# A product-key expert layer: the last 256 tokens as dense products over all experts instead of gathered rows

**Trace summary.** One profiled execution on the slowest core, in us unless ns is written; L12 is line 12 of the kernel. 1 busy time (PEld: TensorE's weight loads), 2 busy tenths in 40 slices (PEclk: granted clock), 3 DMA queues, 4 the chain that ended last, 5 costly groups with the idle time before them and its releaser, 6 DMA issues.

```text
span 3661.3 us, 37255 instructions
## 1 busy us (share of the span) xinstructions
PE 2462.4 (67%) x12120; PEld 1530.5 (42%) x12120; DVE 2183.5 (60%) x5111; ACT 587.5 (16%) x1505; POOL 2239.3 (61%) x2086
## 2 busy tenths in 40 slices
PE   8898993557987877666987877667797740133355
PEld 6685872334744544433645544423463410000010
DVE  5243899876368677644359777655446669744400
ACT  3220421112013201221003311221101010000000
POOL 0000577657546766767656766767756767777774
PEclk9899996777988988877999988867898875556666
DMA  5224899789989999999999999999999999999997
GB/s 174 83 73 156 336 407 350 287 298 365 411 321 342 409 407 385 336 350 367 403 412 375 409 406 390 347 337 393 379 413 379 409 410 410 409 409 409 409 410 317
DMA packets 367625, 1290.23 MB, mean 352 GB/s; under 512 B 39468, under 2 KB 68148, under 8 KB 362308
## 3 DMA queue, kind: packets, MB, share of 16 engines
q0 software_dynamic: 294912, 1073.87, 75.5%
q1 hardware_dynamic: 66760, 201.39, 14.8%
q10 hardware_dynamic: 5760, 12.59, 0.9%
HBM read 1274.72 MB, written 12.98 MB: 352 GB/s over the span
## 4 chain that ended last, share of the span: by engine, by line
DMA 26%; PE 25%; DVE 19%; POOL 13%; issue 12%; DVEq 3%; ACT 2%; SPq 0%; ACTq 0%; POOLq 0%
DMA ring<-in_ev,idxT 11%; PE banks L1491 9%; DVE ring L1164 9%; DMA ring<-in_eu,eidx 8%; POOL ring L765 7%; POOL ring L751 5%; PE banks L1501 5%; PE banks L1480 4%; PE banks L1760 3%; DMA arena<-in_eu,eidx 2%; DMA arena<-in_ev,idxT 2%; POOL arena L765 1%; PE banks L1683 1%; PE banks L1496 1%; PE banks L1541 1%
## 5 line engine op out<-in xcount | busy, mean ns | idle before, releaser
L751 POOL DMA_INDIRECT ring<-in_eu,eidx x938 | 1066.1, 1137 | 901.0 <-DVE eidx L1450 424.3
L765 POOL DMA_INDIRECT ring<-in_ev,idxT x894 | 960.3, 1074 | 396.8 <-issue 249.3
L1164 DVE CUSTOM_DVE_ANT_0 ring<-ring,h_cur 128x1024 f32<-128x1024 f32 x768 | 907.0, 1221 | 159.6 <-DMA ring<-in_eu,eidx 158.3
L1480 PE MATMUL banks<-ring,wide 128*32 128x512 f32 x3576 | 641.2, 799 | 483.8 <-DMA ring<-in_ev,idxT 410.2
L1491 PE MATMUL banks<-arena,wslot 128*128 128x256 f32 (+1 forms) x3248 | 750.9, 390 | 18.1 <-DMA wslot<-in_w_pq 9.5
L1491 PEld LDWEIGHTS banks<-arena,wslot 128*128 128x128 f32 (+1 forms) x3248 | 625.7, 195 | 172.8 <-issue 66.5
L1480 PEld LDWEIGHTS banks<-ring,wide 128*32 128x32 f32 x3576 | 121.2, 131 | 814.2 <-DMA ring<-in_ev,idxT 396.8
L1164 DVE CUSTOM_DVE_ANT_0 ring<-ring,banks 128x1024 f32<-128x1024 f32 x170 | 205.5, 1221 | 109.2 <-DMA ring<-in_eu,eidx 103.0
L1501 PE MATMUL banks<-arena 128*128 128x128 f32 x1408 | 229.9, 326 | 58.9 <-ACT arena L934 42.3
L1501 PEld LDWEIGHTS banks<-arena 128*128 128x128 f32 x1408 | 210.8, 235 | 91.5 <-ACT arena L934 52.6
L1480 PE MATMUL banks<-arena,wide 128*32 128x512 f32 x520 | 145.5, 907 | 109.2 <-DMA ring<-in_ev,idxT 58.6
(11 more groups left out here) (293 smaller groups left out, 2815.6 us busy)
## 6 DMA issues: line engine op xcount, KB each, us to landing
wslot<-in_w_pq SPq DMA_DIRECT2D x64, 576.0 KB, 8.0
wslot<-in_w_mix SPq DMA_DIRECT2D x24, 1536.0 KB, 9.9
wslot<-in_w_qkv SPq DMA_DIRECT2D x48, 512.0 KB, 7.0
wslot<-in_w_fqk SPq DMA_DIRECT2D x32, 512.0 KB, 7.9
wslot<-in_w_out SPq DMA_DIRECT2D x8, 2048.0 KB, 10.4
ring<-in_eu,eidx POOLq DMA_INDIRECT x938, 13.8
ring<-in_ev,idxT POOLq DMA_INDIRECT x894, 12.3
wslot<-in_w_z SPq DMA_DIRECT2D x16, 512.0 KB, 7.3
```

What stands on the lines that cost most here:

```text
L751: pool.indirect_dma_start(out=place(UPOS[k]), out_offset=None, in_=eu, in_offset=bass.IndirectOffsetOnAxis(ap=eidx[:, n % (2 * TT), c // T ...
L765: pool.indirect_dma_start(out=place(VPOS[k]), out_offset=None, in_=ev, in_offset=bass.IndirectOffsetOnAxis(ap=idxT[:, n % (2 * TT), t:t + ...
L1164: dve.tensor_tensor_reduce(out=row, in0=row, in1=h_cur[:, n % 3, :] if n < NT - TT else hp[n % 2], scale=1.0, scalar=0.0, op0=ALU.mult, op ...
L1480: last = pe.matmul(BY[k][32 * j:32 * j + 32, :], wide32[:, at:at + 32], place(VPOS[4 * q + j])[:, k * 512:(k + 1) * 512], start=(m == 0), ...
```

**Starting point.**

- median of 3 runs: 3658.35 us (3651.99 to 3662.47)
- profiled execution: 3663.17 us, span 3661.3 us
- PE / PEld / DVE: 67% / 42% / 60% of the span
- ACT / POOL: 16% / 61%
- DMA: 1290.23 MB, mean 352 GB/s
- gathers (indirect DMAs): 1073.87 MB, 75.5% of the 16 engines' span
- chain that ended last: DMA 26%, PE 25%, DVE 19%, POOL 13%, issue 12%
- mean granted TensorE clock: 0.807

**Reference program.**

```python
def _peer(h, wq, keys, u_tab, v_tab):
    ...
    q = (hf @ wq).reshape(t, PEER_HEADS, 2, PEER_DKEY // 2)
    scores = jnp.einsum('thpd,hpnd->thpn', q, keys).astype(jnp.float32)
    top_s, top_i = lax.top_k(scores, PEER_TOPK)
    cand = top_s[:, :, 0, :, None] + top_s[:, :, 1, None, :]
    cand_idx = top_i[:, :, 0, :, None] * PEER_NKEYS + top_i[:, :, 1, None, :]
    best_s, best_pos = lax.top_k(cand.reshape(t, PEER_HEADS, PEER_TOPK * PEER_TOPK), PEER_TOPK)
    expert = jnp.take_along_axis(cand_idx.reshape(t, PEER_HEADS, PEER_TOPK * PEER_TOPK), best_pos, axis=-1)
    gate = jax.nn.softmax(best_s, axis=-1).astype(h.dtype)
    ...
    def block(args):
        h_blk, e_blk, g_blk = args
        u = jnp.take(u_tab, e_blk, axis=0)
        act = jax.nn.gelu(jnp.einsum('td,tkd->tk', h_blk, u), approximate=False) * g_blk
        vv = jnp.take(v_tab, e_blk, axis=0)
        return jnp.einsum('tk,tkd->td', act, vv)
```

**Modification.** The last block gathers nothing. Its chosen pairs of key indices and its gates are transposed (`gx`). In 16 units `dg` and beside the later `de` units, a 128x32 matrix of gates is built for each token and each quarter of the first key index: one-hot rows of the second index are multiplied on TensorE with one-hot rows of the first that carry the gates. In 64 units `de`, each for two values of the first index (256 experts), the table `u`, transposed on the host, and `v` are streamed by plain DMAs; all 256 tokens are multiplied with all of them, passed through Gelu, multiplied with the gates, and summed in PSUM over all 16,384 experts. `dy` is the residual and the norm of the last block. The gathers of the first three blocks are paced up to unit `de` 26 instead of the last block's first `top`; the ring keeps 18 places and gives up 8 of them late.

```diff
@@ -30,12 +30,19 @@
 MA = (FH // 2) * 2 * TT
 ARENA = 16134
 NR = 18
-NX = 9
+NG = NT - TT
+LAST = NB - 1
+CH = 32
+GT = 8
+EV = 2 * GT
+NS = 8
+LENT = list(range(8, 16))
 NU, NQ = 16, 8
 PHASE = 4
 LAG = 8
 
 SECOND, VSECOND = 160, 64
+ENDS = 26
 NCAND = 2 * TOPK // 2 + (TOPK - 1) * TOPK // 2
 
 
...
@@ -93,13 +100,14 @@
             units += [(k, b + 1, j) for k, j in after[done:upto]]
             done = max(done, upto)
         assert done == len(after)
+    units += [("gx", LAST, 0)] + [("dg", LAST, i) for i in range(T // EV)] + [("de", LAST, p) for p in range(P // 2)] + [("dy", LAST, 0)]
     return units
 
 
 UNITS = order()
 SHARE = {"sm": 1.0, "sv": 7.0, "nrm": 6.0, "conv": 3.5, "z": 5.0, "rT": 1.5, "fqk": 3.5, "fv": 5.0, "prod": 12.0, "lev": 5.0, "wu": 4.0,
          "ws": 3.0, "o": 4.0, "og": 8.0, "att": 2.5, "ato": 1.5, "ot": 4.0, "mix": 9.0, "wo": 6.0, "ln": 9.0,
-         "top": 3.5, "cand": 6.5, "sel": 6.5, "idx": 3.0}
+         "top": 3.5, "cand": 6.5, "sel": 6.5, "idx": 3.0, "gx": 3.0, "dg": 2.4, "de": 3.6, "dy": 0.0}
 
 
 def share(kind, b):
...
@@ -116,8 +124,7 @@
 def pace():
 
     first = UNITS.index(("idx", 0, 0))
-    last = UNITS.index(("idx", NB - 1, 0))
-    alone = UNITS.index(("top", NB - 1, 0))
+    alone = UNITS.index(("de", LAST, ENDS))
     total = sum(share(kind, b) for kind, b, i in UNITS[first + 1:alone])
 
     second = UNITS.index(("att", 1, 0))
...
@@ -139,20 +146,14 @@
             if n < second:
                 want = P + round((SECOND - P) * run / levels)
             else:
-                want = SECOND + round((T * (NB - 1) - SECOND) * (run - levels) / (total - levels))
+                want = SECOND + round((P * NG - SECOND) * (run - levels) / (total - levels))
         dots.append(max(dots[-1], min(want, ready, dots[-1] + 8)))
-    while dots[-1] < P * NT:
-        dots.append(min(P * NT, dots[-1] + 4))
-    dots += [P * NT] * 56
+    assert dots[-1] == P * NG
     opened = next(s for s in range(len(dots)) if dots[s] >= P) + 1
     for s in range(1, len(dots)):
         edge = P * (toks[-1] // P + 1)
-        ready = dots[s] - P - LAG if dots[s] < P * NT else toks[-1] + 4
-        step = 4
-        if alone < s <= last + 1:
-
-            begin = toks[alone]
-            ready, step = begin + round((T * (NB - 1) - begin) * (s - alone) / (last + 1 - alone)), 8
+        ready = dots[s] - P - LAG if dots[s] < P * NG else toks[-1] + 8
+        step = 8 if s > alone else 4
         if s <= second:
             ready = VSECOND * (s - opened) // (second - opened) if s > opened else 0
         elif dots[s] < T:
...
@@ -198,24 +200,24 @@
 
 def slots():
 
-    begin = UNITS.index(("top", NB - 1, 0)) + 1
     at = UPOS + VPOS
-    wide = min([UPOS[k] for k in range(DOTS[begin], P * NT)] + [VPOS[k] for k in range(TOKS[begin], P * NT)])
+    begin = UNITS.index(("dg", LAST, 8))
+    lent = min([UPOS[k] for k in range(DOTS[begin], P * NG)] + [VPOS[k] for k in range(TOKS[begin], P * NG)])
     turns, slot, before, held = list(range(NR)), [], [], {}
     for p in range(len(at)):
-        if p == wide:
-            turns = list(range(NR, NR + NX)) + turns
+        if p == lent:
+            turns = [n for n in turns if n not in LENT]
         n = turns.pop(0)
         turns.append(n)
         slot.append(n)
         before.append(held.get(n))
         held[n] = p
-    return slot, before, wide
+    last = [held[n] for n in LENT]
+    return slot, before, max([U_AT[p] + 1 for p in last if p in U_AT] + [0]), max([V_AT[p] // 4 + 1 for p in last if p in V_AT] + [0])
 
 
 WEIGHED = [s - 1 for s in BEGUN]
-SLOT, BEFORE, WIDE = slots()
-PLACED = UNITS.index(("idx", NB - 1, 0)) + 1
+SLOT, BEFORE, LENT_DOTS, LENT_QUADS = slots()
 
 
 PITEMS = ([("sm", 0)] + [("qkv", c) for c in range(12)] + [("z", q) for q in range(4)]
...
@@ -399,6 +401,17 @@
             (tv, ti, tf, cand, bv, bi, gsum, pos, fab, top1, eq)] * (NB - 1)
         EIDF = [eidf[:, 0:1, :], eidf1]
         assert r.at <= ARENA - 2 * GH * P
+
+
+        fb8 = r.take(TT, SEL)
+        abT = r.take(2, T)
+        gT = r.take(T)
+        iota = r.take(P)
+        hotB = [Region(at).take(GT, P) for at in (0, D * (NS + 1))]
+        hotA = [qp[:, k, :].rearrange("p (a b) -> p a b", a=GT) for k in range(2)]
+        act8 = [Region(after_rows + KB * T + 2 * T + 512 * k).take(2, T) for k in range(2)]
+        G = [wslot[:, :, :].rearrange("p h (a t) -> p (h a) t", t=T),
+             ring[:, LENT[0]:LENT[-1] + 1, :].rearrange("p s (a t) -> p (s a) t", t=T)]
 
         r = Region(after_z)
 
...
@@ -495,12 +514,13 @@
 
         def place(p):
 
-            if SLOT[p] < NR:
-                return ring[:, SLOT[p], :]
-            return arena[:, D * (SLOT[p] - NR + 1):D * (SLOT[p] - NR + 2)]
-
-        hp = [banks[:, 1024 * (1 + k):1024 * (2 + k)] for k in range(2)]
-        assert D * (NX + 1) <= after_rows and 32 % (2 * PHASE) == 0
+            return ring[:, SLOT[p], :]
+
+        def stream(j):
+
+            return arena[:, D * (j % NS + 1):D * (j % NS + 2)]
+
+        assert D * (NS + 2) <= after_rows and 32 % (2 * PHASE) == 0
 
         def weights(name, n):
             half, q, size = home(name, n)
...
@@ -679,6 +699,29 @@
                 if i + 1 < PH:
                     scored(b, i + 1)
 
+            def rows_of(j):
+
+                a = j // 2
+                sp.dma_start(stream(j), ev[a * P:(a + 1) * P, :] if j % 2 else euT[a]).then_inc(s_w[j % NS // 4][j % 4], 16)
+
+            def gx(b, i):
+                sp.wait_ge(s_hTe, TT * NB)
+                sp.wait_ge(s_h1st, 16 * NB)
+                for j in range(NS):
+                    rows_of(j)
+
+            def de(b, p):
+                for k in range(2):
+                    a = 2 * p + k
+                    if 2 * a + NS < 2 * P:
+                        sp.wait_ge(s_ds, DONE + a + 1)
+                        rows_of(2 * a + NS)
+                for k in range(2):
+                    a = 2 * p + k
+                    if 2 * a + NS < 2 * P:
+                        sp.wait_ge(s_dv, DONE + a + 1)
+                        rows_of(2 * a + NS + 1)
+
             fetch_xT(0)
             for item in range(2):
                 fetch(*PITEMS[item])
...
@@ -768,6 +808,10 @@
                 ).then_inc(s_quad[k // 4 % NQ], 16)
 
             for s in range(1, len(DOTS)):
+                if UNITS[s - 1] == ("top", LAST, 0):
+                    pool.wait_ge(g["oT"], TT * NB)
+                    pool.wait_ge(g["S"], TT * NB)
+                    pool.iota(iota, [[1, P]], base=0, channel_multiplier=0, allow_small_or_imprecise_dtypes=True).then_inc(s_iota, 1)
                 us, vs = range(DOTS[s - 1], DOTS[s]), range(TOKS[s - 1], TOKS[s])
                 for i in range(max(len(us), len(vs))):
                     if i < len(us):
...
@@ -1072,21 +1110,71 @@
                     act.wait_ge(s_iT, i + 1)
                     act.activation(idxT[:, i, :], B[5 * i][:, 0:P], ACT.Copy).then_inc(s_ixT, 1)
                     return
+                if b == LAST:
+                    return
                 act.wait_ge(s_iT, b + 2)
                 if b >= 2:
                     act.wait_ge(s_vq, (P // 4) * TT * (b - 1))
                 act.activation(idxT[:, TT * b % (2 * TT):TT * b % (2 * TT) + TT, :],
                                B[0][:, 0:TT * P].rearrange("p (a b) -> p a b", a=TT), ACT.Copy).then_inc(s_ixT, 1)
 
-            work = {"sv": sv, "conv": conv, "z": z, "rT": rT, "fqk": fqk, "fv": fv, "nrm": nrm, "prod": prod, "lev": lev, "wu": wu,
+            def gx(b, i):
+                act.wait_ge(s_gxt, DONE + 1)
+                act.activation(flat(abT), B[2][:, :], ACT.Copy)
+                act.activation(gT, B[3][:, 0:T], ACT.Copy).then_inc(s_gxv, 1)
+
+            def gates_of(n):
+
+                c, i = divmod(n, T // EV)
+                if n == T // EV:
+                    act.wait_ge(s_dot, LENT_DOTS)
+                    act.wait_ge(s_vq, LENT_QUADS)
+                if c >= 2:
+                    act.wait_ge(s_dw, DONE + CH // 2 * (c - 1))
+                act.wait_ge(s_gm, DONE + 2 * (n + 1))
+                act.activation(G[c % 2][:, :, EV * i:EV * (i + 1)].rearrange("p a t -> p t a"),
+                               B[1][:, :].rearrange("p (t a) -> p t a", t=EV), ACT.Copy).then_inc(s_gev, 1)
+
+            def gelu_of(p):
+                act.wait_ge(s_ds, DONE + 2 * (p + 1))
+                if p >= 2:
+                    act.wait_ge(s_dv, DONE + 2 * (p - 1))
+                act.activation(flat(act8[p % 2]), B[0][:, :], ACT.Gelu).then_inc(s_dgl, 1)
+
+            def dg(b, i):
+                gates_of(i)
+
+            def de(b, p):
+                if p == 0:
+                    gelu_of(0)
+                if p + 1 < P // 2:
+                    gelu_of(p + 1)
+                if p + CH // 2 < P // 2:
+                    gates_of(p + CH // 2)
+                if p == P // 2 - 14:
+                    for n in range(NG, NT):
```

(176 more changed lines are left out.)

7 lines of the change are left out of this document (2 added, 5 removed).

**Forecast.** DMA was taken to bound the kernel up to the last selection, DVE that selection; 2,590 + 145 + 90 + 286 + 272 + 169 + 20 = 3,572 us, so 3,570 was predicted, between 3,420 and 3,720, faster at 0.76.

**After the run.** Change in run time: +11.9%.

| | before | after |
|---|---|---|
| median | 3656.68 us (3651.99 to 3662.47, 8 runs) | 4093.01 us (4086.48 to 4096.94, 8 runs) |
| span of the profiled execution | 3661.3 us | 4083.1 us |
| PE / DVE / POOL busy | 2462.4 / 2183.5 / 2239.3 us | 3381.9 / 2162.1 / 1730.3 us |
| DMA | 1290.23 MB, mean 352 GB/s | 1156.52 MB, mean 283 GB/s |

The ratio is 1.1192, 95% interval 1.1179 to 1.1204: 436 us slower. The forecast was 3,570 us, faster.

What follows compares the result with a forecast made beforehand.

Steps and rivals of the forecast that it cites:

- 64 dense pairs: After the opening units: 26 pairs beside gathers 286 us, 17 with late row gathers 272, the other 21 pairs 169.
- end: The stretch behind the last dense pair, put at 20 us.
- The pair at 7.3 us: Dense products of one pair of expert columns, without gate products: 2 x (1.89 + 1.75) = 7.3 us.
- The early gain: Before the last selection: gathers spread over more units, 150 fewer there, so it starts near 2,590 us, not 2,775.
- The rival that the mixers are held by their own chains: Before the last selection: chains, not DMA, bind; start stays 2,775 us, the whole ends near 3,750; slower had 0.19.
- The selection at 145 us: Last selection of experts: some 90 gathers beside it, bound by DVE, about 145 us by estimate.
- The opening units at 90 us: Sixteen units ahead of the dense pairs: two mask sets each at DVE's 1.2 us for 1,024 elements, 90 us.
- The late row gathers at 16 us a pair: In 17 dense pairs: eight late row gathers each, 6.3 MB, hence 16 us of DMA a pair, 272 us.

**Why the prediction was wrong.**

The forecast was 3,570 us; the kernel took 4093.01 instead of 3656.68. The main cause: the dense products cost TensorE twice what the prediction charged, and so the end of the kernel went from one full resource, the DMA, to another, TensorE, that needs more time for the same 256 tokens. In the 64 dense pairs of the kernel after (units `de`, 256 experts each) TensorE was busy for 1,155 of 1,156 us and waited 0.7 us for other engines' results or data; 929 us of that were records of the dense products (456 for the scores, the products with the table `u`, and 473 for the values, those with `v`), 176 of gate products, 77 of sums of gathered rows (they overlap by some 28 us). What they replaced were 512 gathers of 0.52 MB, by estimate 655 us of DMA at the 410 GB/s of the kernel before.

| stage | predicted, us | measured, us | off |
|---|---|---|---|
| start of the last selection | 2,590 | 2,574 | -16 |
| the selection | 145 | 207 | +62 |
| 16 opening units | 90 | 130 | +40 |
| 64 dense pairs | 727 | 1,156 | +429 |
| end | 20 | 16 | -4 |
| sum | 3,572 | 4,083 | +511 |

**The pair at 7.3 us.** This is the step that failed: the price of the dense products of a pair, without gate products. It took "128x256 x8, 1.89 us" in the timeline before for eight products, and "128x512 x32, 14.00 us" for 32. They are eight and 32 records, and a float32 product leaves two, so the same time had done half as many products, and each costs twice what was charged. In the kernel after, the 16 scores products of a pair are 32 records in 7.09 us, and the eight value products are 16 records in 7.11. A pair costs 13.8 us without gate products, where 7.3 were charged, and 17.4 with them. Two pairs near the end, start and length:

```profile
3852.58 7.09 PE L1629 MATMUL banks<-arena 128*128 128x256 f32 x32
3859.51 7.03 PE L2007 MATMUL banks<-arena 128*128 128x512 f32 x16
3866.38 5.80 PE L1629 MATMUL banks<-arena 128*128 128x256 f32 x26
```

48 x 17.4 + 16 x 13.8 = 1,056 us, 329 more than the 727 charged. The measured 1,156 is another 100 more. 77 of them are the sums of gathered rows, which add to the time once TensorE is full and for which the prediction has no term of its own. The values add some 18: their records sum to 473 us, where 64 times 7.11 would be 455, and in some pairs they took 8.55 us at a granted clock of 0.83. The profile before could have shown the factor of two: the second merge product has 8 products of 128x512 in each of 4 units of 4 blocks, 128 in all, and its group there has x256:

```profile
L1760 PE MATMUL banks<-wslot,arena 128*128 128x512 f32 x256 | 112.0, 596 | 2.9 <-issue 2.9
```

Nor was the row "x8" a whole call: the view began at 2,725 us and cut it. In the trace it is the end of 48 records in 10.65 us, from 2,715.89 us on, for the 24 products of one merge unit.

The Trainium skill states a price of float32 in "FP8 and Floating Point Precision", section TensorE Precision Notes: "True FP32: 4 passes through PE array". The trace agrees in size, at the higher clock in both kernels and in half as many records: with the upper 16 bits alone the scores of a pair took 2.06 us where the float32 ones took 7.09, a factor of 3.4, and the values 1.75 instead of 7.11, a factor of 4.1.

**Shown by runs.** With the dense products reading only the upper 16 bits of each float, transfers and all else unchanged, the kernel took 3594.27 us, 499 less than the kernel after and 1.7% below the kernel before in a single execution. That is close to the predicted 3,570, in part by luck: the selection and the opening units were still some 100 us longer than predicted there, and the pairs took 667 us, 60 less than the 727 charged. With one eighth of the streamed bytes and the same products it took 4087.26. With one gate product of eight it took 3857.67. So the float32 price of the dense products alone makes the difference between a kernel that is 12% slower and one that is about as fast as before, and neither the bytes nor the gates do.

**The early gain was right.** The prediction let the last selection start some 185 us earlier than the 2,775 us it read, because a full DMA sets the pace of the mixers; it started 210 us earlier (2,574 against 2,784), with the DMA share still at 1.01 just before. The rival that the mixers are held by their own chains did not come true. With the gathers put back ahead of the last selection the start was 2,775 us again and the kernel took 4250.3 us.

**The selection at 145 us.** It was taken to be bound by VectorE, with some 90 gathers beside it. It took 207 us, 23 more than before (2,784 to 2,968 us). Before, VectorE was busy for 122 of the 184 us and took no dot product of a gathered row in them: those of the three blocks had all been done. The new pace moves 52 of them into the selection, 62 us with their accumulator reads, and VectorE is busy for 178 of 207 us. So VectorE was named rightly, and its work was guessed too low: 122 and 62 us already make 184. The two selections, before and after (us, then busy us of PE, PEld, DVE, ACT, POOL, then clock, DMA share, GB/s):

```profile
2784.00:2968.00 184.00, 138.53 (x805) 72.47 (x801) 121.81 (x524) 19.82 (x68) 133.52 (x137) 0.88 1.01 399
2574.00:2781.00 207.00, 107.87 (x539) 65.50 (x535) 177.81 (x622) 19.13 (x62) 117.56 (x108) 0.76 0.88 328
```

**The opening units at 90 us.** The 16 units `dg`, which build the first gates, were charged by VectorE's masks. They took 130 us, as TensorE's gate products ran at the lower clock there (granted 0.54), twice as long as later: 7.04 us for the 32 records of a unit against 3.65, and then waited for the copy that frees their bank. With seven of eight gate products left out, the units waited for the masks instead and took 75 us. In the pairs the gate products were charged at 3.1 us for sixteen, near the 3.65 measured; that was luck in part, as the 195 ns taken for a product is the mean of one weight-load record, and each product has two. Timeline of the kernel after:

```profile
2804.67 7.03 PE L1973 MATMUL banks<-arena 128*128 128x32 f32 x32 [1.14 <-ACT wslot L1135]
2812.85 7.04 PE L1973 MATMUL banks<-arena 128*128 128x32 f32 x32 [1.14 <-ACT wslot L1135]
```

**The late row gathers at 16 us a pair.** They were charged as the bound of 17 pairs (6.3 MB at 410 GB/s are 15.4 us, not 16). They never bound: at 17.4 us and more a pair TensorE was slower than the 6.3 MB, and the window with them, 3,400 to 3,800 us, shows PE full at 266 GB/s. Only with the dense products in 16 bits did waits for streams (54 us) and rows (44 us) appear.

**What to carry to other kernels.**

Before a price is read from a timeline, match the number of records with the number of instructions in the code: one group whose loop counts are known is enough, and here it would have shown the factor of two. A view of a timeline should begin well before the group that is read, as a row at its edge is cut. Replacing gathers by dense products moves the load from one resource to another, so the two prices for the same tokens must stand side by side: here an estimated 655 us of DMA against some 1,100 us of TensorE's dense and gate products in float32, while the dense products with 16-bit operands left the whole kernel at 3594 us. Work that is spread out to relieve one engine lands on another: the dot products moved into the selection filled VectorE there.

**What the runs showed of the hardware that was not expected.**

A float32 product here is two records and two weight loads, and in time 3.4 to 4.1 times its 16-bit form (7.09 against 2.06 us for sixteen 128x256 products, 7.11 against 1.75 us for eight of 128x512, at the higher clock).

A narrow product is far from cheap: sixteen gate products of 32 columns took 3.65 us, 228 ns each, against 443 ns for one with 256 columns (7.09 / 16). The weight loads of its group sum to 281.8 us against 280.5 of its matmuls.

TensorE's granted clock stayed at 0.54 through the 131 us of the opening units although PE's records fill 116 of them. It had fallen in the selection, to 0.61 from 2,700 to 2,780 us, with PE busy for 24 of these 80 us. In the opening units shown above PE stood idle for 1.14 us before each unit's products, waiting for a copy. Over the first 489 us of the dense pairs, with PE full, it was 0.99. With seven of eight gate products left out, and PE busy for 29 of 75 us in the opening units, it was 0.57 there. What sets it in this stage was not tried.
